# Halo sums on VectorE in the up projection, raw query weights, and less VectorE work per head pair: one edit of an encoder block on 8 cores

## What was changed

Four places are edited.

1. **Halo on VectorE.** Of the first four up units of a group (two of group 0) TensorE no longer multiplies the halo. `halo_sums` on VectorE multiplies each partition's 1024 gate and value weights by that partition's activation of one halo token and adds to `acc` (128x1024 for each of 2 tokens): four instructions of 128x1024 per unit. Four matmuls with a constant `token` matrix of 32 columns then add `acc` over the partitions into the same PSUM bank. A ring slot of such a unit also waits for VectorE (`acc`).
2. **Raw query units.** GpSimd adds `h_hi` and `h_lo` of the own 128 tokens once (`h_own`, 128x2048), and TensorE multiplies it with the query weights as they land: 16 products of fp32 in place of 48 of fp32r, with no rounding and no remainder; six slots `q_raw` in place of two.
3. **Periods.** VectorE's `sum_mod` moves from between `grown(l)` and `step(l+1)` to between `step(l)` and `grown(l)`, and the preparation of pair p+1 moves likewise. ScalarE takes over the scaling of keys and values (`scaled_keys`, `scaled_values`) and the factor `t2` of the keys; the subtraction behind the scan goes (the exponent is taken of the scan shifted by one token, and a column of ones is set once). `SHARE` and `LAST_SHARE` change.
4. **Beginning.** VectorE masks a slice after the first of two `sum_mod`; the keys of pair 0 are mixed before the latents; the third ring slot of the first weights lies behind the first split unit, so that this unit is split before the last slice is done; six products of pair 1 run ahead of the two transposes.

```diff
-SHARE = {"start": 10, "first": 8, "second": 3, "solve": 4, "solved": 5, "chain": 3, "end": 1}
+SHARE = {"start": 8, "first": 9, "second": 4, "solve": 3, "solved": 4, "chain": 2, "end": 2}
-LAST_SHARE = {"start": 4, "first": 4, "second": 1, "solve": 2, "solved": 3, "chain": 2, "end": 0}
+LAST_SHARE = {"start": 1, "first": 1, "second": 0, "solve": 1, "solved": 2, "chain": 1, "end": 0}
...
+            def load_q(j):
+                if j < 2:
+                    sp.wait_ge(s["lo_ready"], stage_unit(KV_STAGES, 2 + j) + 1)
+                elif j < 6:
+                    sp.wait_ge(s["unit_used"], stage_unit(KV_STAGES, 1 + j // 2) + 1)
+                else:
+                    sp.wait_ge(s["unit_used"], stage_unit(LAST_STAGE, j - 6) + 1)
+                sp.dma_start(m["q_raw"][:, j % 6, :], d["w_in"][stage_unit(LAST_STAGE, j)])\
+                  .then_inc(s[f"q_loaded{j % 6}"], 16)
...
+                queries = {6: {4: (0,), 5: (1,)}, 7: {0: (2, 3), 1: (4, 5)}}.get(p, {})
...
-            for u in range(UNITS_IN):
+            for u in range(stage_unit(LAST_STAGE, 0)):
                 remainder(u)
+            pool.wait_ge(s["bc"], NPAIR)
+            pool.tensor_tensor(h_own, m["h_hi"][:, :, OWN].bitcast(F32), m["h_lo"][:, :, OWN].bitcast(F32),
+                               ALU.add).then_inc(s["h_own"], 1)
...
+            def scaled_keys(f):
+                act.wait_ge(s["unit_used"], stage_unit(f, 1) + 1)
+                act.wait_ge(s["kc"], f)
+                act.activation(k, b_k[:], ACT.Copy, scale=omm(8 + f)).then_inc(s["scaled_kv"], 1)
+            def scaled_values(f):
+                act.wait_ge(s["unit_used"], stage_unit(f, 3) + 1)
...
+                act.activation(v[f % 2], b_v[:], ACT.Copy, scale=omm(16 + f)).then_inc(s["scaled_kv"], 1)
...
+                act.activation(t2, a, ACT.Identity, scale=half_bias("k_a", q), bias=m["rest_ka"][:, q:q + 1])
...
-                act.activation(t1, t1, ACT.Exp, scale=-DECAY_C).then_inc(s["e_ex"], 1)
+                act.activation(chunks(t1)[:, :, 1:CH], chunks(L)[:, :, 0:CH - 1], ACT.Exp, scale=-DECAY_C)
...
-                dve.tensor_tensor(t1, L, sw, ALU.subtract).then_inc(s["scan_x"], 1)
...
-                dve.tensor_scalar(t2, a, -1.0, half_bias("k_a", q), ALU.add, ALU.mult).then_inc(s["t2"], 1)
...
-                dve.scalar_tensor_tensor(out=k, in0=t2, scalar=1.0, in1=k, op0=ALU.add, op1=ALU.mult).then_inc(s["k2"], 1)
+                dve.tensor_tensor(k, t2, k, ALU.mult).then_inc(s["k2"], 1)
...
-                for u in (2 * n, 2 * n + 1):
-                    sum_mod(u)
+                sum_mod(2 * n)
+                if n >= 1:
+                    mask(n - 1)
+                if n >= 2:
+                    low_part(n - 2)
+                sum_mod(2 * n + 1)
...
             shifted(lat2[:], bank[7][:], 26, "lat")
             shifted(lat3[:], bank[0][:], 27, "lat")
-            keys(0)
...
                 w, h = split(n % 3)
-                if per == 6:
...
+                if f == LAST_STAGE:
+                    mm = pe.matmul(b_v[:], h_own[:, x, :], m["q_raw"][:, j % 6, n * T:(n + 1) * T], start=x == 0,
+                                   stop=x == KD - 1)
...
+        def on_vector(g):
+            return 2 if g == 0 else 4
...
+                if n - SLOTS in sums_done:
+                    sp.wait_ge(s["acc"], sums_done[n - SLOTS])
...
-                    for c in range(4):
-                        mm = pe.matmul(bank[UH[g % 2]][QUARTER[c], :], h2[:, 2 * i + c // 2, 0:QT],
-                                       unit(n)[:, cols(c)], start=i == 0, stop=i == UPU - 1)
+                    if i >= on_vector(g):
+                        for c in range(4):
+                            mm = pe.matmul(bank[UH[g % 2]][QUARTER[c], :], h2[:, 2 * i + c // 2, 0:QT],
+                                           unit(n)[:, cols(c)], start=i == on_vector(g), stop=False)
                     mm.then_inc(s["used"], 1)
+                pe.wait_ge(s["acc"], sums_before(g + 1))
+                for c in range(4):
+                    mm = pe.matmul(bank[UH[g % 2]][QUARTER[c], :], con(m, "token", HALO * QT)[:, c // 2 * QT:(c // 2 + 1) * QT],
+                                   acc[:, c // 2, cols(c % 2)], start=False, stop=True)
+                mm.then_inc(s["acc_used"], 1)
...
+            def halo_sums(g, units):
+                for i in units:
+                    n = up_unit(g, i)
+                    wait_stream(dve, n)
+                    for par in range(2):
+                        for t in range(HALO):
...
+                                dve.scalar_tensor_tensor(out=acc[:, t, :], in0=w, scalar=column, in1=acc[:, t, :],
+                                                         op0=ALU.mult, op1=ALU.add).then_inc(s["acc"], 1)
...
+            halo_sums(0, range(on_vector(0)))
             for g in range(FGROUPS):
+                if g + 1 < FGROUPS:
+                    halo_sums(g + 1, range(2))
...
                 dve.tensor_tensor(hid[:, g % 2], conved[:, 0], conved[:, 1], ALU.mult).then_inc(s["hid"], 1)
+                if g + 1 < FGROUPS:
+                    halo_sums(g + 1, range(2, 4))
```

More of the change, by code:

```diff
@@ L339, in stage_mix @@
             s[f"piece_loaded{j}"] = nc.alloc_semaphore(f"mx_piece_loaded{j}")
+        for j in range(6):
+            s[f"q_loaded{j}"] = nc.alloc_semaphore(f"mx_q_loaded{j}")
         for j in range(2):
@@ L527, in _ @@
                 mods = list(range(2 * KD + p * PAIR_MODS + MSLOTS, min(2 * KD + (p + 1) * PAIR_MODS + MSLOTS, MODS)))
-                units = [stage_unit(p + 3, j) for j in range(4)]
-                after = (2, 4, 5)
-                if p == NPAIR - 1:
-                    units = list(range(stage_unit(LAST_STAGE, 4), UNITS_IN))
-                    after = (1, 3, 5)
+                units = [stage_unit(p + 3, j) for j in range(4)] if p + 3 < LAST_STAGE else []
+                queries = {6: {4: (0,), 5: (1,)}, 7: {0: (2, 3), 1: (4, 5)}}.get(p, {})
                 for n, u in enumerate(mods):
@@ L536, in _ @@
                         load_low(p + 2)
-                    for _ in range(after.count(n)):
+                    if units and n in (2, 4, 5):
                         load_unit(units.pop(0))
+                    for j in queries.get(n, ()):
+                        load_q(j)
                 for u in units:
                     load_unit(u)
+            for j in (6, 7):
+                load_q(j)
             sp.wait_ge(s["mod_summed"], MODS)
@@ L646, in _ @@
             round_unit(stage_unit(1, 0))
+            act.wait_ge(s["block_used"], KD)
             for n in range(4):
@@ L939, in pair @@
                 step(0)
-                grown(0)
                 if ahead:
@@ L944, in pair @@
                 sum_mod(next(mods))
+                grown(0)
                 step(1)
@@ L947, in pair @@
                     inverse_norm(q)
+                sum_mod(next(mods))
                 grown(1)
@@ L1132, in _ @@
                 first_part(n)
+            pe.wait_ge(s["h_lo"], KD)
+            for x in range(6):
+                product(1, x)
             pe.wait_ge(s["own"], 4)
@@ L1137, in _ @@
             mm.then_inc(s["gd_turned"], 1)
-            pe.wait_ge(s["h_lo"], KD)
-            for x in range(24):
+            for x in range(6, 24):
                 product(1, x)
@@ L1746, in up_unit, with sums_before @@
             return KD + g * UPU + max(g - 1, 0) * DNU + i
+        def on_vector(g):
+            return 2 if g == 0 else 4
+        def sums_before(g):
+            return sum(4 * on_vector(e) for e in range(g))
+        sums_done = {up_unit(g, i): sums_before(g) + 4 * (i + 1) for g in range(FGROUPS) for i in range(on_vector(g))}
         def down_unit(g, i):
```

130 lines of the change are left out of this document (78 added, 52 removed).

## The program it belongs to

```python
h = rms_norm(x, g_pre_mix) * (1.0 + scale_m) + shift_m          # x is (512, 2048), fp32
p = h @ w_in                                                    # 4416 columns
y_rwkv = rwkv7_mixer(p[..., :RWKV_COLS], ...)                   # 16 heads of 64, state recurrence over time
y_mla = mla_mixer(p[..., RWKV_COLS:], ...)                      # 8 heads, latent attention, causal by chunks of 64
o = concatenate([y_rwkv, y_mla]) @ w_out
x = x + gate_m * rms_norm(o, g_post_mix)
h = rms_norm(x, g_pre_ffn) * (1.0 + scale_f) + shift_f
u = h @ w_ffn_up                                                # 2048 x 11264
uc = conv_b + conv_w[2]*u[t] + conv_w[1]*u[t-1] + conv_w[0]*u[t-2]
x = x + gate_f * rms_norm((gelu(gate) * val) @ w_ffn_down, g_post_ffn)
```

## Baseline

| | |
|---|---|
| median of 3 runs | 1206.12 us (1205.59 to 1206.84) |
| the profiled execution's own time | 1204.74 us |
| span of its slowest core (core 4) | 1203.0 us (cores 1189.8 to 1203.0) |
| PE / DVE / ACT / POOL busy | 1038.0 / 577.5 / 298.9 / 140.2 us |
| mix until the last copy of the query latent | 0 to 694.5 us |
| attention, output projection, norms | 694.5 to 831.8 us |
| MLP | 831.8 to 1203.0 us |

### Profiler output for the unedited kernel

How to read it: one execution, slowest core, us unless ns; L and a number is a source line. 1 busy time by engine, 2 the same in 40 slices (tenths; PEclk the granted TensorE clock), 3 DMA queues, 4 the chain that set the end, 5 groups by cost and what they waited for, 6 DMA issues and landing times. The chain is left out here.

```text
span 1203.0 us, 22138 instructions; the slowest of 8 cores (1189.8 to 1203.0 us)
## 1 busy us (share of the span) xinstructions
PE 1038.0 (86%) x9870; PEld 557.2 (46%) x9870; DVE 577.5 (48%) x901; ACT 298.9 (25%) x583; POOL 140.2 (12%) x60
## 2 busy tenths in 40 slices
PE   4467688999899898989887688996999999999985
PEld 1233345776667676767665475423222222222211
DVE  6756762787878787878785353012111111111002
ACT  3311113424343333333322233002211111111102
POOL 0411102211121221213022300000000000000000
PEclk9789988999999999999998689897999999999998
DMA  9899975255556464646374498795899999999996
GB/s 289 314 309 339 342 278 191 63 192 205 177 185 211 150 212 159 211 176 234 134 265 164 176 312 313 240 345 223 309 330 343 344 331 347 344 338 343 342 335 223
DMA packets 47512, 310.91 MB, mean 258 GB/s; under 512 B 5300, under 2 KB 5300, under 8 KB 15160
## 3 DMA queue, kind: packets, MB, share of 16 engines
q1 hardware_dynamic: 46552, 306.86, 74.2%
q10 hardware_dynamic: 864, 2.62, 0.6%
HBM read 308.41 MB, written 1.05 MB: 257 GB/s over the span
## 5 line engine op out<-in xcount | busy, mean ns | idle before, releaser
L745 DVE CUSTOM_DVE_ANT_0 work<-work,vec 128x2048 f32<-128x2048 f32 x96 | 242.4, 2532 | 47.6 <-DMA work<-in_w_mod 47.6
L1999 DVE SCALAR_TENSOR_TENSOR ff_conved<-ff_ut,vec,ff_conved 128x64 f32<-128x64 f32 x88 | 24.7, 281 | 311.3 <-ACT ff_conved L1927 310.8
L556 POOL TENSOR_TENSOR w_lo<-w_raw,w_hi 128x1024 fp32r<-128x1024 f32 x40 | 114.8, 2872 | 428.1 <-ACT w_hi L576 428.1
L1081 PE MATMUL bank<-h_hi,w_hi 128*128 128x512 f32 x256 | 111.7, 436 | 1.8 <-DVE z L738 1.8
L1081 PE MATMUL bank<-h_hi,w_lo 128*128 128x512 f32 x256 | 111.0, 434 | 0.0
L1081 PE MATMUL bank<-h_lo,w_hi 128*128 128x512 f32 x256 | 104.9, 410 | 0.0
L1056 PE MATMUL bank<-piece,work 128*128 128x320 f32 x128 | 50.5, 551 | 48.8 <-DVE work L751 48.6
L1848 PE MATMUL bank<-stream_h,ff_h 128*64 128x512 f32 x328 | 80.9, 615 | 2.0 <-DMA stream_h<-in_w_up 2.0
L1911 ACT ACTIVATE ff_u<-bank 128x512 f32<-128x512 f32 x11 | 6.6, 597 | 253.1 <-PE bank L1852 253.1
L1848 PE MATMUL bank<-work,ff_h 128*64 128x512 f32 x264 | 65.4, 617 | 4.5 <-ACT ff_h L1903 2.9
L1056 PEld LDWEIGHTS bank<-piece,work 128*128 128x128 f32 x128 | 29.7, 242 | 73.4 <-DVE work L751 44.1
(11 more groups left out here) (315 smaller groups left out, 1560.3 us busy)
## 6 DMA issues: line engine op xcount, KB each, us to landing
work<-in_w_mod SPq DMA_DIRECT2D x96, 1024.0 KB, 7.1
stream_h<-in_w_up SPq DMA_DIRECT2D x41, 1024.0 KB, 24.3
work<-in_w_up SPq DMA_DIRECT2D x33, 1024.0 KB, 20.9
work<-in_w_down SPq DMA_DIRECT2D x22, 1024.0 KB, 32.0
w_raw<-in_w_in SPq DMA_DIRECT2D x40, 512.0 KB, 5.9
stream_h<-in_w_down SPq DMA_DIRECT2D x15, 1024.0 KB, 26.2
piece<-in_pieces SPq DMA_DIRECT2D x16, 896.0 KB, 11.2
stream_ring<-in_w_up SPq DMA_DIRECT2D x14, 1024.0 KB, 23.3
```

The lines of the kernel that those rows point to most:

```text
L556: pool.tensor_tensor(m["w_lo"][:, u % 2, :], m["w_raw"][:, u % 2, :], m["w_hi"][:, u % 2, :].bitcast(F32), ALU.subtract).then_inc(s["lo_re ...
L745: dve.tensor_tensor_reduce(buf[:, u % MSLOTS, :], buf[:, u % MSLOTS, :], silu[:], 1.0, vec(m, "b_mod", c), ALU.mult, ALU.add, accum_out=m[ ...
L1081: mm = pe.matmul((b_k if j < 2 else b_v)[:], w[:, u % 2, i * P:(i + 1) * P], h[:, k_, :], start=k_ == 0 and n % 3 == 0, stop=k_ == KD - 1 ...
L1999: dve.scalar_tensor_tensor(out=conved[:, v, j % 4, :], in0=ut[:, v, j % 4, HALO - 1:N - 1], scalar=conv(n, 4 * v + 1), in1=conved[:, v, j ...
```

## Measured

Run time went down by 4.7%.

The changed kernel takes 1148.03 us (median of 4 executions, 1146.57 to 1151.53) against 1205.86 us of the kernel before in the same comparison: ratio 0.953, 95% interval 0.950 to 0.956. The forecast was 1143.6 us (1128 to 1164). A median is over all executions, a ratio only over those in which no die ran long at a lower clock. The profiled execution took 1151.53 us, its span is 1149.8 us on core 3, the slowest.

What follows compares the result with a forecast made beforehand. It took the pairs to be bound by TensorE's list plus its waits, the MLP by the DMA weight stream. Gains 7.5 + 31.5 + 21 + 2.5 = 62.5 us off 1204.7, plus 1.4, gave 1143.6 us (1128 to 1164).

Steps and rivals of the forecast that it cites:

- Beginning, -7.5: Before pair 0: earlier mask and keys first give 6.7 us, earlier free weight slots 0.8; bounds 4 and 12.
- The mechanism of the mask: Beginning: the mask no longer waits for the slice's second modulation sum and its weights, some 3.6 us earlier.
- Pairs, -31.5: Pairs 0 to 6: waits and clock dips of 34.2 us go, 2.8 us of new waits come; bounds 15 and 36.
- the block on the subtraction: Pairs: GpSimd's remainder stretches VectorE's subtraction, TensorE waits 2.64 us; removing it gives 18.5 us over seven pairs.
- The small new waits: Pairs 0 to 6: an allowance of 0.4 us per pair, 2.8 us in all.
- rival 2: Pairs: the remainder blocks the modulation sum behind `step(2)` instead, up to 2.4 us; 1161 us; 15 of 100.
- the slack behind `grown`: Pairs: a transposition and four products, 1.6 us, before `begin(l+1)` needs `grown`, would cover a delay of it.
- Last pair, -21: Last pair: 17.7 us of waits go, products cost 2.5 more; 46 us instead of 67; bounds -12 and -25.
- 18 + 4.4 + 17: Last pair: five levels take 18 + 4.4 us; `tu`, the solution and seven chain steps 17 more.
- MLP, -2.5: MLP: halo sums on VectorE free the first weight slots earlier, gaining 2.5 us; bounds +4 and -5.
- signs of being wrong: Period of 55 us, waits for `grown(2)` or `h_own`, stream gaps behind releases of units 0 to 3, halo sums over 2 us.
- Rival 4: MLP: VectorE's halo sums hold the ring of weight slots; at 2.6 us a sum, 1244 us; 2 of 100.

Runs made afterwards that it cites:

- two sets and an even release: Changed kernel with two sets of halo sums in turn and only two units of group 1 on VectorE instead of four: 1141.64 us, ratio 0.947.
- both undone: Changed kernel with the subtraction behind the scan back on VectorE and VectorE's old order within a pair: 1179.31 us, ratio 0.977.

## Review

### Why the prediction was right, and where it was not

**Beginning, -7.5: measured -9.9** (medians -11.0). The mechanism of the mask is right, its share was mis-sized: 5.9 us instead of 3.6, and 5.1 of the medians' 11.0 are left for the keys and what comes with them, where 3.1 + 0.8 stood. The first product came at 186.74, the forecast "near 187", but on the core where it comes last; in the medians it moved by 9.3 us. Some 2 us more were won between it and the start of pair 0, for which the sum has no term.

**Pairs, -31.5: measured -30.7**, a period of 52.65 (52 to 53 was forecast). The division behind it was off. The prediction put down 2.64 us a pair to the block on the subtraction, and called the wait one for `grown`, though the row names `step`. Taking the subtraction back costs 0.7, taking the order back 2.4 (1.0 us of waits for `norm`, 1.5 for `step`), both 3.4, the old shares 0.7. If the last two add, which no run shows, that makes 4.1 of the period's 4.2 us. So it was not the instruction that was removed but what stands between the remainder and `step`: in the old order the block moves to the modulation sum, 4.50 us, and TensorE waits all the same. The shares had no term of their own. The small new waits were sized well: 0.44 us a pair for ScalarE's copy, where 0.4 stood in the sum.

**The rule of the Trainium skill**, SBUF — State Buffer, section Who interferes with whom, stood behind rival 2 (15 of 100): a VectorE instruction with two SBUF inputs and a GpSimd one that reads SBUF exclude each other, so the block moves. By that rule, the trace agrees: L873 0.28 to 1.91, the modulation sum 2.34 to 4.50, and 2.39 and 2.40 us of GpSimd beside them. But behind `step(2)` it costs the sum only 0.4 us. That is not the reason the forecast gave against the rival, the slack behind `grown`: the remainder did not start when `step(2)` ends, as the rival had it, but 1.8 us ahead of the sum. Whether the slack would cover a whole block no run shows, so here the forecast was partly lucky.

**Last pair, -21: measured -22.0** (medians -20.3). A level takes 4.37 us (`step` from 588.69 to 606.19 in four), 4.5 was worked out. The terms written down add to 18 + 4.4 + 17 = 39.4, not to 44; what is missing is the way to the first `step`, 4.3 us (584.40 to 588.69). The clock recovered to 1.00 on three cores and but for one dip on the other five; GpSimd's sum of 128x2048 took 4.56 us (4.8 forecast) and was covered.

**MLP, -2.5: measured +8.1.** This is the step that failed: "VectorE is free at 829.6 and done with units 0 and 1 at 834.8 and 840.0 ... Unit 3 of group 1 is released 1.5 us later". It took VectorE to go straight on to group 1, and passed over the wait for the closing matmuls of group 0 (`acc_used`), that is 16.82 us on core 0. One of its own signs of being wrong came, late releases behind units 2 and 3 of a group, in group 1. The size of a sum (1.28 us, forecast 1.3) and the idleness of TensorE later on were right. The runs part the miss: without halo sums 371.7 us, with one set 374.2, with two sets 370.8, with two sets and an even release 366.5. So the gain that was forecast exists and is larger (4.6 us against the kernel before), but this kernel turns it into a loss of 3.1 (2.4 by its six cores at full clock). The other 5 us of the +8.1 show only on the two cores at 0.81, of which one is the slowest.

**Sum.** Forecast 1143.6, measured 1148.0: 4.4 us too low. The profiled execution took 1151.5 where its own sum was 1142.2, 9.3 more: MLP +10.6, attention +1.2, pairs +0.8, last pair -1.0, beginning -2.4. Errors of both signs lie in it, so that the total came nearer than the MLP term is in part luck. One small slip: all terms at their better bounds give 1126.7 us of the profiled execution's kind, 1128.1 with the 1.4 us, and not 1126.

**Rival 4** (VectorE holds the ring from t = 2.0) fell with t = 1.28. In its place a wait did hold the ring, once, in the first group.

### What to carry to other kernels

Where two engines share an accumulator in turns, read the wait that protects its reuse: with one buffer the second engine's list stops for a whole group, and everything behind it, here a convolution and four slot releases, comes late. A stream that saturates later gains only from the releases in the phase when it has holes; look for the latest issue there, not for the mean load, and move work off the slow releaser in those groups alone (4 units did as well as 40). The clock tells the same: 0.81 on a core cost some 5 us where it fell on those first 50 us, and nothing that could be seen 50 us later. And a stretched instruction that is removed hands its stretch to the next one of its kind: ask what stands between it and the wait, and change the order if that is a path.

### What the runs showed of the hardware

A granted clock of 0.81 showed in 7 of the 12 other profiled runs besides the changed kernel's first, always on two cores at once (0 and 1, 2 and 3, 6 and 7; for 31 to 35 us also 4 and 5), for some 135 to 160 us in all: in the MLP (the changed kernel twice, with the old mask order, with the old query units), or from 50 us on in the first part and the first pairs (old order, both undone, two sets with an even release, old shares). Where it lies in the first part, pair 0 begins at 217 to 222 us instead of 209 to 217 (the old mask order left aside). None of the kernels with two sets, or without sums, shows it in the MLP, but neither do three of those with one set, and a fourth only near the end; whether the halo sums have to do with it stays open.

What it costs depends on the place. Over its whole stretch TensorE is busy all the time. Where it begins 9 to 11 us into the MLP the MLP takes 378.3 and 379.3 us, at 29 to 30 us 375.1 and 376.9, and from 50 us on 372.4 to 374.2 (six cores of three runs), as on cores at full clock.
